# Second stack: index logits weighted by diagonal TensorE products in place of VectorE sums

### What does this kernel compute?

```python
logits = jnp.einsum('bqhd,bsd->bqhs', iqb, ik32) * (IDX_DIM ** -0.5)   # 8 index heads of 64
score = jnp.einsum('bqh,bqhs->bqs', iwb, jax.nn.relu(logits))          # weighted sum over heads
score = jnp.where(allowed[None], score, -jnp.inf)
top_val, top_idx = lax.top_k(score, topk)                              # topk = 128
```

### Which lines change?

The weighted sum over heads moves from VectorE to TensorE. For each query block i and head h, ACT writes a diagonal matrix of 128 by 128 with the head's weight for each query (`head_weights`, 24 of them a layer, 8 at a time). TensorE multiplies each diagonal with the rectified logits of its head and accumulates the 8 heads in one PSUM bank (5 for odd i, 4 for even i); these are float32 products of 128 rows and 128 (i + 1) columns, issued one step behind the logits. The logits now use one pair of banks, 6 and 7. VectorE copies each finished sum out of PSUM once and adds the chunk mask to its last 128 columns.

```diff
-LOGIT_BANKS = (6, 4)
+    head_weights = ar[:, B2_QK + 2 * S:B2_QK + 8 * S].rearrange("p (i h n) -> p i h n", i=QT - 1, h=HEADS2)
@@ scalar
+                act.wait_ge(sem["weights_ready"], 1)
+
+                def weight_diagonals(i):
+                    for h in range(HEADS2):
+                        act.activation(head_weights[:, i - 1, h, :], ident, ACT.Copy,
+                                       scale=weight_rows[:, i, h:h + 1]).then_inc(sem["diagonal"], 1)
+
+                weight_diagonals(1)
                 for s, (i, j) in enumerate(LOGITS):
                     n, b = P * (i + 1), s % 2
                     act.wait_ge(sem["logit"], s + 1)
-                    if s >= 2:
-                        act.wait_ge(sem["weighed"], 2 * (s - 1))
-                    act.activation(tmp[:, 2 * b:2 * b + 2, 0:n], ps[:, LOGIT_BANKS[b]:LOGIT_BANKS[b] + 2, 0:n], ACT.Relu,
+                    act.activation(tmp[:, 2 * b:2 * b + 2, 0:n], ps[:, 6:8, 0:n], ACT.Relu,
                                    scale=DH ** -0.5).then_inc(sem["rectified"], 1)
+                    if j == 1 and i + 1 < QT:
+                        weight_diagonals(i + 1)
                     if s == 3:
                         split_high(act, mem, sem, 5, b_used(5))
@@ vector
-                own.mark(dve.tensor_scalar(small[:, SB_IW:SB_IW + QT * HEADS2], ps[:, 5, 0:QT * HEADS2], HEADS2 ** -0.5, None, ALU.mult))
-                own.settle()
-                for s, (i, j) in enumerate(LOGITS):
-                    n, out = P * (i + 1), score[:, i - 1, 0:P * (i + 1)]
-                    dve.wait_ge(sem["rectified"], s + 1)
-                    for e in range(2):
-                        values, scale = tmp[:, 2 * (s % 2) + e, 0:n], weight_rows[:, i, 2 * j + e:2 * j + e + 1]
-                        if j == e == 0:
-                            dve.tensor_scalar(out, values, scale, None, ALU.mult).then_inc(sem["weighed"], 1)
-                        else:
-                            dve.wait_ge(sem["weighed"], 2 * s + e)
-                            dve.scalar_tensor_tensor(out=out, in0=values, scalar=scale, in1=out,
-                                                     op0=ALU.mult, op1=ALU.add).then_inc(sem["weighed"], 1)
-
-                dve.wait_ge(sem["weighed"], 2 * len(LOGITS))
+                dve.tensor_scalar(small[:, SB_IW:SB_IW + QT * HEADS2], ps[:, 5, 0:QT * HEADS2], HEADS2 ** -0.5, None, ALU.mult)\
+                    .then_inc(sem["weights_ready"], 1)
                 for i in range(1, QT):
-                    edge = score[:, i - 1, P * i:P * (i + 1)]
-                    own.mark(dve.tensor_tensor(edge, edge, cst[:, C_CHUNK:C_CHUNK + P], ALU.add))
+                    bank, edge = 4 + i % 2, P * i
+                    dve.wait_ge(sem["weighed"], i)
+                    own.mark(dve.tensor_copy(score[:, i - 1, 0:edge], ps[:, bank, 0:edge]))
+                    dve.tensor_tensor(score[:, i - 1, edge:edge + P], ps[:, bank, edge:edge + P], cst[:, C_CHUNK:C_CHUNK + P], ALU.add)\
+                        .then_inc(sem["scored_keys"], 1)
+
+                dve.wait_ge(sem["scored_keys"], QT - 1)
@@ tensor
                 def logits(s):
-                    i, j = LOGITS[s]
-                    if s == 1:
-                        pe.wait_ge(sem["weighed"], 1)
-                    if s >= 2:
-                        pe.wait_ge(sem["rectified"], s - 1)
-                    for e in range(2):
-                        half = slice(DH * e, DH * (e + 1))
-                        last = pe.matmul(ps[:, LOGIT_BANKS[s % 2] + e, 0:P * (i + 1)], iq[half, j, P * i:P * (i + 1)], ik[half, 0:P * (i + 1)],
-                                         start=True, stop=True)
-                    last.then_inc(sem["logit"], 1)
+                    if s < len(LOGITS):
+                        i, j = LOGITS[s]
+                        if s:
+                            pe.wait_ge(sem["rectified"], s)
+                        for e in range(2):
+                            half = slice(DH * e, DH * (e + 1))
+                            last = pe.matmul(ps[:, 6 + e, 0:P * (i + 1)], iq[half, j, P * i:P * (i + 1)], ik[half, 0:P * (i + 1)],
+                                             start=True, stop=True)
+                        last.then_inc(sem["logit"], 1)
+                    if s:
+                        i, j = LOGITS[s - 1]
+                        n, b = P * (i + 1), (s - 1) % 2
+                        pe.wait_ge(sem["rectified"], s)
+                        pe.wait_ge(sem["diagonal"], HEADS2 * (i - 1) + 2 * j + 2)
+                        if s == 1:
+                            pe.wait_ge(sem["mean"], 1)
+                            pe.wait_ge(sem["weights_ready"], 1)
+                        if i == 3:
+                            pe.wait_ge(sem["scored_keys"], 1)
+                        for e in range(2):
+                            last = pe.matmul(ps[:, 4 + i % 2, 0:n], head_weights[:, i - 1, 2 * j + e, :], tmp[:, 2 * b + e, 0:n],
+                                             start=(j == e == 0), stop=(j == 3 and e == 1), skip_group_check=True)
+                        if j == 3:
+                            last.then_inc(sem["weighed"], 1)
...
-                product_tile(pe, mem, sem, 5, P, B_TILE[5] + 1, mem.gh, mem.gl)
+                product_tile(pe, mem, sem, 5, P, B_TILE[5] + 1, mem.gh, mem.gl, before=lambda k: logits(len(LOGITS)) if k == 1 else None)
```

More of the change, by code:

```diff
@@ L1289, in second_stack_layer @@
             "scored maxed exped scaled_done turned untangled weighted pair_high pair_low updated branch_scaled added zeroed hidden hidden_high "
-            "hidden_low padded pool_own"))
+            "hidden_low padded pool_own weights_ready diagonal scored_keys"))
         with nc.Block() as block:
```

### Where does the old version spend its time?

One profiled execution on the slowest core, in us unless ns is written; L12 is line 12 of the kernel. 1 busy time (PEld: TensorE's weight loads), 2 busy tenths in 40 slices (PEclk: granted clock), 3 DMA queues, 4 the chain that ended last, 5 costly groups with the idle time before them and its releaser, 6 DMA issues. The chain is left out here.

```text
span 2606.2 us, 29311 instructions
## 1 busy us (share of the span) xinstructions
PE 2427.2 (93%) x11390; PEld 1951.3 (75%) x11398; DVE 1483.1 (57%) x2110; ACT 841.4 (32%) x1171; POOL 352.1 (14%) x275
## 2 busy tenths in 40 slices
PE   7999999997998999999798888999969888899996
PEld 5877888886786888888676767888857676788885
DVE  6775454455776644544479747344447975734543
ACT  4554222233445322223332443222223244322221
POOL 1001000010200100001036422000023642200002
PEclk9999999999999999999799999999989999999998
DMA  4211322222121223222121111222221111122222
GB/s 148 103 61 57 113 97 83 96 97 100 61 103 49 83 97 107 96 87 96 52 73 63 65 50 64 97 97 96 97 72 67 65 65 52 62 97 100 96 94 81
DMA packets 33301, 217.75 MB, mean 84 GB/s; under 512 B 4128, under 2 KB 4384, under 8 KB 7840
## 3 DMA queue, kind: packets, MB, share of 16 engines
q1 hardware_dynamic: 33184, 216.18, 23.5%
HBM read 214.07 MB, written 2.10 MB: 83 GB/s over the span
## 5 line engine op out<-in xcount | busy, mean ns | idle before, releaser
L332 PE MATMUL ps<-gh,wh 128*128 128x512 f32 (+1 forms) x1728 | 697.9, 404 | 96.9 <-DVE gl L473 61.6
L332 PE MATMUL ps<-gl,wh 128*128 128x512 f32 (+1 forms) x1728 | 680.3, 394 | 0.0
L332 PE MATMUL ps<-gh,wl 128*128 128x512 f32 (+1 forms) x1728 | 680.1, 394 | 0.0
L307 ACT ACTIVATE wh<-wr 128x2048 fp32r<-128x2048 f32 x196 | 374.1, 1909 | 560.2 <-PE ps L332 560.2
L313 DVE TENSOR_TENSOR wl<-wr,wh 128x2048 fp32r<-128x2048 f32 x176 | 406.1, 2308 | 244.6 <-ACT wh L307 244.6
L332 PE MATMUL ps<-hh,wh 128*128 128x512 f32 x1280 | 504.1, 394 | 2.2 <-ACT arena L704 2.2
L332 PE MATMUL ps<-hh,wl 128*128 128x512 f32 x1280 | 499.3, 390 | 0.0
L332 PE MATMUL ps<-hl,wh 128*128 128x512 f32 x1280 | 499.0, 390 | 0.0
L332 PEld LDWEIGHTS ps<-gh,wh 128*128 128x128 f32 (+1 forms) x1728 | 327.6, 190 | 196.7 <-DVE gl L473 67.4
L332 PEld LDWEIGHTS ps<-gl,wh 128*128 128x128 f32 (+1 forms) x1728 | 328.1, 190 | 72.8 <-issue 5.3
L332 PEld LDWEIGHTS ps<-gh,wl 128*128 128x128 f32 (+1 forms) x1728 | 327.4, 189 | 72.1
(11 more groups left out here) (204 smaller groups left out, 2374.8 us busy)
## 6 DMA issues: line engine op xcount, KB each, us to landing
wr<-in_weights SPq DMA_DIRECT2D x198, 1024.0 KB, 4.7
x<-in_xt SPq DMA_DIRECT2D x1, 2048.0 KB, 12.0
out_yt<-x SPq DMA_DIRECT2D x1, 2048.0 KB, 7.2
tmp<-in_positions SPq DMA_DIRECT2D x4, 256.0 KB, 3.6
arena<-in_gates SPq DMA_DIRECT2D x2, 512.0 KB, 4.9
arena<-in_embed SPq DMA_DIRECT2D x2, 512.0 KB, 5.6
par<-in_params_b SPq DMA_DIRECT2D x2, 274.0 KB, 3.5
par<-in_params_a SPq DMA_DIRECT2D x2, 157.5 KB, 2.7
```

Source lines behind the costliest of these rows:

```text
L307: act.activation(mem.wh[:, c % 2, :], mem.wr[:, c % 2, :], ACT.Copy).then_inc(sem["high"], 1)
L332: done = pe.matmul(out, stationary, moving, start=(first and n == 0), stop=(last and n == 2), skip_group_check=True)
```

### How long did it take before?

| | before |
|---|---|
| median of 3 runs | 2607.3 us (2605.78 to 2608.44) |
| the profiled execution's own time | 2607.97 us |
| its span | 2606.2 us |
| PE busy | 2427.2 us (93%) |
| VectorE (DVE) busy | 1483.1 us (57%) |
| ACT busy | 841.4 us (32%) |
| GpSimd (POOL) busy | 352.1 us (14%) |

### What happened to the run time?

Slower: a run takes 1.1% more time than it did.

The kernel after takes 2635.1 us (2634.4 to 2636.2, 4 runs) against 2607.4 us, a ratio of 1.0107 with a 95% interval of 1.009 to 1.0125: 27.8 us slower, 13.9 us for each of the two layers. The profiled execution has a span of 2633.8 us against 2606.2 us. Over the whole span PE is busy for 2452.7 us (25.5 more) and DVE for 1447.3 us (35.8 less).

The account below looks back on a forecast made before the run. TensorE was taken to set the pace while the logits run. Products of 15.4 us, start-up of 3.6 and half a microsecond for the relu made 19.5 us a layer; two layers, +38 us, gave 2645 us, range 2632 to 2656.

Parts of the forecast that it names:

- the wait for the first relu: In the logits stretch, the relu comes behind ACT's first 8 diagonals: half a microsecond a layer.
- The forecast's own terms: Per layer: 15.4 us of diagonal products, 3.6 us of start-up and weight loads, half a microsecond for the relu; 19.5 us.
- mostly off the path: While the logits run, TensorE sets the pace, so the VectorE work taken away mostly does not set the time.
- idle before each pair of sums: While the logits run, VectorE idles over a microsecond before each pair of weighted sums, waiting for ACT's relu.
- The price per column: Diagonal products on TensorE: 0.43, 0.64 and 0.85 us each for 256, 384 and 512 columns, 15.4 us a layer.
- The start-up of 0.3 us a step: Start-up and exposed weight loads of the diagonal products: 0.3 us for each of 12 steps, 3.6 us a layer.
- The tail: Behind the last logits: one copy and one addition replace three additions, 0.9 us less; the last weighing gives that back.
- The waits absorb nothing: Behind the index score, GpSimd's 11.8 us and TensorE's 6.4 us waits slide with TensorE's delay and absorb none of it.
- the chain: VectorE's picks and rotation, GpSimd's split, then TensorE; starts from the last diagonal product and one copy, sliding with TensorE.
- The way to a faster kernel: Diagonal columns at a quarter of the price, about 4 us a layer, and the 6.4 us GpSimd wait shrinking: 2602 us.

### Why was the prediction right, and why its size was not?

The prediction said 2645 us, with a range of 2632 to 2656, for a kernel of 2607 us; it measured 2635.1 us. The direction, the cause and the range held, the range by 3 us. The growth was 27.8 us where 38 was forecast, and the steps that missed are named below. All but one of them, the wait for the first relu, made the forecast too long, so the result isn't owed to misses that cancel. The forecast's own terms, 19.5 us a layer, add up to 39 and not 38.

**The main cause.** The added time is the columns of the 24 float32 diagonal products a layer on TensorE, the engine that paces this stretch. A step of the product loop with logits grew from 2.22 to 3.08 us with 256 columns, from 2.43 to 3.72 with 384 and from 2.64 to 4.36 with 512: 15.5 us a layer. With half of the products left out the kernel took 2620.9 us instead of 2635.1, and the stretch from the first logits to VectorE's next drain of a product tile fell by 7.74 us. With the products in one fast pass it took 2613.9 us, and the stretch fell by 11.4 us.

**VectorE was mostly off the path, but not idle before each pair of sums, as the forecast had it.** Before, it idled 1.1 to 1.4 us ahead of the last three pairs, but the steps with 384 columns took 1.1 us a sum and VectorE did six of them in a row without a gap, behind an idle time of 0.18 us. It had caught up before the last pair, so this cost nothing at the end.

**The price per column was right.** The forecast took it from the logits groups of the trace before: 128 more columns cost a pair of logits products of 64 rows 0.21 us, which run side by side; products of 128 rows were taken one after the other, at twice that. It gave 15.4 us a layer; 15.5 were measured. The Trainium skill's page "TensorE: Matmul & The Clock Gate", in "Part 3: Packing small matmuls", says that matmuls with K below 128 in distinct row groups run concurrently. The traces agree: going from 256 to 512 columns adds 0.42 us to a pair of 64-row products (0.21 us twice), and 0.86 us to a pair of 128-row products (0.86 to 1.72 us).

**The start-up of 0.3 us a step was wrong.** It added 3.6 us a layer for exposed weight loads. None show: a pair of products costs 0.86, 1.29 and 1.72 us with 256, 384 and 512 columns, in the proportion of the columns with no remainder, and with one product left in each step the first costs 0.86 us with 512 columns and the second another 0.86. This is the largest miss, 7.2 of the 10 us.

**The wait for the first relu was under-sized**, 0.5 us forecast, 1.29 us in the trace, because ACT's eight diagonals take 2.45 us and stand ahead of the relu in its queue. Writing one diagonal instead of eight removed that wait and shortened the stretch by 1.35 us, but the median of the kernel was 2635.4 us, no less. In its profiled execution, the shortest of four with 2632.5 us, the stage behind took 0.8 us more again in each layer.

**The tail was set at no gain and gained 1.3 us a layer.** The forecast took 0.9 us off for the additions that go and gave it back for the last diagonal products, which sit one k step into the next tile. From the last logits group to the drain it was 5.52 us before, and after 7.66 us with 3.44 us of diagonal products in it, 4.22 us without. This cancels the wait for the relu almost exactly. That the drain came 15.5 us later, as much as the products alone cost, is owed to this.

**"The waits absorb nothing" held.** From the drain behind the index score to the end of the picks it took 72.4 to 72.5 us in both layers of all six kernels measured, because VectorE's picks and rotations run without a gap, and GpSimd and TensorE follow them. TensorE's product behind its wait for GpSimd's split starts 22.21 us behind the drain before and after, and the wait stayed at 6.48 us (6.36 before). So the delay of the drain is passed on, all of it. TensorE's wait of 1.2 us ahead of the first tile of chunk 6 went, but since the product behind the later wait still starts 22.21 us behind the drain, this paid nothing. Making VectorE idle for 16 us ahead of the last sum bought no more than the 1.3 us of the tail.

**A term was missing behind the chain.** The drain came 15.5 us later counted from the first logits, but the attention scores only 14.3 us later in the first layer and 14.7 in the second. From the drain to the scores took 81.45 us instead of 82.73 us, and 81.58 instead of 82.44. In that stage TensorE waits 3.9 us for GpSimd, and its granted clock is then down to 0.50, the 1.2 GHz level, for a while: in the 8 us behind the wait it did 38 matmuls at a mean clock of 0.62 before, and 49 at 0.79 after. The stage is 2.1 us shorter in both layers together, and the shorter time at the low clock goes with it. This is read from the traces alone: all twelve stages of the six kernels are short with 0.79 and long with 0.62 to 0.69, but no run changed the clock by itself, and what sets it differently is open.

Both layers together: 31.06 us more to the drains, 2.14 us less from there to the scores, and 1.32 us less outside these stretches, where the code is the same. That makes the 27.6 us by which the spans of the two profiled executions differ. The last 1.3 us have no shown cause.

**The way to a faster kernel that the forecast named** was a quarter of the column price together with a shorter wait for GpSimd, for 2602 us. The first half was made: with one-pass products, at 4.2 us a layer, the kernel took 2613.9 us. The other half didn't come: the wait stayed at 6.15 us. What VectorE's sums were worth at most shows in the kernel before with 21 of its 24 sums a layer left out: 2600.0 us, 3.7 us a layer in the median and 2.5 us in the stretch to the drain, for 16.4 us of busy time a layer. The cheapest form of the products that was measured costs 4.2 us and a wait of 1.3 us, more than that.

The Trainium skill's page "FP8 and Floating Point Precision", in "TensorE Precision Notes", says that true float32 takes four passes through the array. The traces come near that ratio: 1.72 us for the pair of 512 columns in float32, 0.47 us in one pass, 3.7 times.

### What carries over to other kernels?

Work moved to the pacing engine has to be paid in full, so price it from the step-to-step distance of the loop it joins, and price the relieved engine by what its last few operations hold up, not by its busy time: here 16.4 us of sums were worth 2.5 to 3.7 us a layer, and their replacement cost 15.5. Plain float32 products of full height are a poor home for elementwise sums beside a one-pass product loop. Don't add a start-up cost for each group unless two rows of different sizes show one.

### What did the runs show of the hardware?

- Weight loads of float32 products with 128 columns of weights added nothing that shows at 256 to 512 moving columns: a pair costs 0.86, 1.29 and 1.72 us, in the proportion of the columns, and the second product of a pair costs what the first does, 0.86 us with 512.
- How long the low clock lasts behind a wait of 3.9 us goes with around a microsecond of the stage: drain to scores was 81.45 to 81.58 us in five stages and 82.25 to 82.73 us in seven, at the same work, and both lengths came in the two layers of one execution. Of a saving of 1.35 us a layer 0.8 us came back in this stage.
- VectorE's three additions of 128 by 128 took 1.79 us where one of them started 0.14 us behind an operation of GpSimd's split, and 0.70 us where the split started behind them.
